# A decoder layer on eight cores: the fourth part of x issued by ScalarE's queue

### What does this kernel compute?

```python
def reference(x, c, w_ada, b_ada, norm1_g, w_in, b_in, ...):
    ada = jax.nn.silu(c) @ w_ada[l] + b_ada[l]
    sh1, sc1, g1, sh2, sc2, g2 = jnp.split(ada, 6, axis=-1)
    h = _rmsnorm(x, norm1_g[l]) * (1.0 + sc1[:, None]) + sh1[:, None]
    z = h @ w_in[l] + b_in[l]
    ...                                  # mLSTM heads and sparse attention from z
    x = x + g1[:, None] * y
    h2 = _rmsnorm(x, norm2_g[l]) * (1.0 + sc2[:, None]) + sh2[:, None]
    x = x + g2[:, None] * _peer(h2, ...) # 8 heads x 16 experts per token, rows gathered from HBM
    return _rmsnorm(x, final_g)
```

### What does the change do?

SyncE issues three parts of x where it issued four. ScalarE's queue issues the fourth part between its two small loads. The semaphore and the waits for it are as they were.

```diff
@@ -343,7 +343,7 @@
         @block.sync
         def _(sp):
-            for k in range(4):
+            for k in range(3):
                 sp.dma_start(x[:, 2 * k:2 * k + 2, :], x_in[:, 2 * k:2 * k + 2, :]).then_inc(S(f"xq_in{k}"), 16)
...
@@ -557,6 +557,7 @@
             own = Steps(act, S("act_own"))
             A = act.activation
             act.dma_start(row_src[:, :], rows_in[:, 0:R_G2]).then_inc(S("row_in"), 16)
+            act.dma_start(x[:, 6:, :], x_in[:, 6:, :]).then_inc(S("xq_in3"), 16)
             act.dma_start(cols[:, :], cols_in).then_inc(S("cols_in"), 16)
             for k in (2, 3):
                 act.wait_ge(S(f"xq_in{k // 2}"), 16)
```

### Where does the old version spend its time?

How to read it: one execution, slowest core, us unless ns; L and a number is a source line. 1 busy time by engine, 2 the same in 40 slices (tenths; PEclk the granted TensorE clock), 3 DMA queues, 4 the chain that set the end, 5 groups by cost and what they waited for, 6 DMA issues and landing times.

```text
span 367.1 us, 4619 instructions; the slowest of 8 cores (364.1 to 367.1 us)
## 1 busy us (share of the span) xinstructions
PE 271.7 (74%) x1583; PEld 167.1 (46%) x1583; DVE 233.1 (63%) x551; ACT 148.4 (40%) x378; POOL 101.5 (28%) x110
## 2 busy tenths in 40 slices
PE   6799989998999999739648567098554356665764
PEld 2566656676678757628424233053221232222332
DVE  2688888499998584953993436943448944343453
ACT  1732324695965802303753314332322432222243
POOL 2000000175870000272336432044432072342000
PEclk9999999999999999976878698679855585555899
DMA  7999999999999999999999999999999999999980
GB/s 166 304 338 326 335 337 333 334 338 316 328 337 334 332 321 339 332 326 336 327 347 337 333 336 328 340 330 335 334 339 337 341 342 327 311 350 336 325 287 33
DMA packets 18314, 117.35 MB, mean 320 GB/s; under 512 B 2162, under 2 KB 2162, under 8 KB 6514
## 3 DMA queue, kind: packets, MB, share of 16 engines
q0 software_dynamic: 9648, 67.11, 54.2%
q1 hardware_dynamic: 8498, 49.88, 41.5%
q10 hardware_dynamic: 146, 0.07, 0.1%
HBM read 116.80 MB, written 0.26 MB: 319 GB/s over the span
## 4 chain that ended last, share of the span: by engine, by line
DMA 42%; PE 32%; DVE 11%; ACT 5%; issue 4%; another core or an unknown queue 3%; POOL 2%; SPq 0%; POOLq 0%; DVEq 0%; ACTq 0%
DMA ring<-in_experts,expert 15%; DMA ring_more<-in_experts,expert 8%; DMA ring<-in_experts,half_row 8%; DMA wa_raw<-in_w_a 4%; DMA ada_raw<-in_ada 4%; PE bank L1244 4%; PE bank L1645 3%; PE bank L1245 3%; PE bank L1246 3%; DMA wqo_raw<-in_w_qo 3%; PE bank L1443 2%; PE bank L1290 2%; PE bank L1313 2%; DVE dot_junk L1212 1%
## 5 line engine op out<-in xcount | busy, mean ns | idle before, releaser
L1645 PE MATMUL bank<-ring,diag 128*64 128x256 f32 x352 | 63.3, 498 | 48.3 <-ACT diag L802 45.3
L1212 DVE CUSTOM_DVE_ANT_0 dot_junk<-ring,h_tok 128x1024 f32<-128x1024 f32 x44 | 53.1, 1224 | 53.6 <-DMA ring<-in_experts,expert 50.1
L1645 PEld LDWEIGHTS bank<-ring,diag 128*64 128x64 f32 x352 | 33.0, 174 | 82.7 <-issue 78.7
L541 POOL DMA_INDIRECT ring<-in_experts,expert x41 | 45.9, 1119 | 69.3 <-PE bank L1645 55.0
L1645 PE MATMUL bank<-ring_more,diag 128*64 128x256 f32 x160 | 31.5, 518 | 24.1 <-ACT diag L802 24.1
L798 ACT ACTIVATE gelu<-dots 128x1 f32<-128x1 f32 x64 | 12.8, 200 | 88.9 <-DVE dots L1212 85.9
L1212 DVE CUSTOM_DVE_ANT_0 dot_junk<-ring_more,h_tok 128x1024 f32<-128x1024 f32 x20 | 24.3, 1225 | 26.1 <-DMA ring_more<-in_experts,expert 25.9
L1645 PEld LDWEIGHTS bank<-ring_more,diag 128*64 128x64 f32 x160 | 15.6, 182 | 40.6 <-issue 39.3
L491 POOL TENSOR_TENSOR wv_lo<-wv_raw,wv_hi 128x512 fp32r<-128x512 f32 x8 | 11.4, 1436 | 72.7 <-DVE score L931 68.3
L541 POOL DMA_INDIRECT ring_more<-in_experts,expert x20 | 19.0, 949 | 40.6 <-PE bank L1645 32.9
L802 ACT ACTIVATE diag<-half_sum,coef 128x64 f32<-128x64 f32 x64 | 22.3, 348 | 12.1 <-PE bank L1645 9.8
(11 more groups left out here) (314 smaller groups left out, 506.1 us busy)
## 6 DMA issues: line engine op xcount, KB each, us to landing
ada_raw<-in_ada SPq DMA_DIRECT2D x8, 1024.0 KB, 19.0
wa_raw<-in_w_a SPq DMA_DIRECT2D x8, 872.0 KB, 14.6
ada_early<-in_ada SPq DMA_DIRECT2D x6, 1024.0 KB, 19.6
wqo_raw<-in_w_qo SPq DMA_DIRECT2D x8, 512.0 KB, 10.6
wout<-in_wout SPq DMA_DIRECT2D x4, 1024.0 KB, 15.7
wq<-in_wq SPq DMA_DIRECT2D x4, 1024.0 KB, 19.9
wg<-in_g SPq DMA_DIRECT2D x4, 1024.0 KB
x<-in_x SPq DMA_DIRECT2D x4, 512.0 KB, 8.4
```

Source lines behind the costliest of these rows:

```text
L541: pool.indirect_dma_start(out=ring_slot(n), out_offset=None, in_=experts, in_offset=bass.IndirectOffsetOnAxis(ap=expert[:, pair, k:k + 1], ...
L1212: V.tensor_tensor_reduce(out=dot_junk[:, n % 2, :], in0=ring_slot(n)[:, 0:D], in1=h2_tok[:, :], scale=1.0, scalar=0.0, op0=ALU.mult, op1=A ...
L1645: ins = mm(y_bank[k][below(half), 0:D // 4], diag[:, n % 2, :], v[:, c], start=(n == 0), stop=(n == SLOTS - 1))
```

### What were the times without the change?

| | |
|---|---|
| time, median of 3 runs | 368.34 us (367.62 to 369.43) |
| the profiled execution's own time | 369.26 us |
| its span on the slowest core (core 4) | 367.1 us (cores: 364.1 to 367.1) |
| PE, DVE, ACT, POOL busy | 74%, 63%, 40%, 28% |
| DMA | 117.35 MB, mean 320 GB/s |
| queue of SyncE (q1) | 8498 packets, 49.88 MB, 41.5% of 16 engines' span |
| queue of ScalarE's loads (q10) | 146 packets, 0.07 MB, 0.1% |
| granted TensorE clock, median of a die | 0.837 and 0.839 |

### What happened to the run time?

About level: a run takes 0.47% more time than it did.

| | before | after |
|---|---|---|
| time, median of 6 runs each | 368.23 us (367.54 to 369.43) | 370.28 us (368.46 to 371.16) |
| ratio after to before | | 1.0047, 95% interval 1.0027 to 1.0067 |
| profiled execution: time, span of the slowest core | 369.26 us, 367.1 us (core 4) | 368.46 us, 366.3 us (core 0) |
| first normalised block on VectorE (`scaled`), median of the 8 cores | 20.7 us | 22.4 us |

A forecast was written before the change was run, and what follows sets the result against it. It took the first ada pair to bound the start and DMA traffic (366.7 of 367.1 us span) the whole; minus 0.6 to plus 0.5 us at the start, mostly absorbed, gave no change: 368.4 us, range 367.0 to 370.0.

The forecast's parts named there:

- The first ada pair bounds the start: Kernel start: waits run through this pair, landing at 16.83 us; it lands at most 0.6 us earlier, probably near 16.8 us.
- The columns land near 12 us: ScalarE's queue: constant columns behind 512 KB of x land near 12 us, not 9.5 us; silu slips by some tenths.
- VectorE's 1.04 us of idle time before its first product: VectorE before its first product on the ada pair, at 16.97 us: this idleness takes up the silu's slip.
- The strongest way to slower: Columns after 14 us hold silu and last square 2 us or more, delaying buffer release and loads: about 370.3 us; slower 0.12.
- What follows hides small shifts: After the start: small shifts either way are hidden, as the next long wait is for a queue filled ahead.
- the load of wa_raw: Next long wait after the start: 14.99 us from issue to landing, DMA engines 9 tenths busy; not a late issue.
- 117.35 MB at a mean of 320 GB/s: Whole kernel: bytes moved at the mean rate make 366.7 us of its 367.1 us span.

### Why the prediction missed by a little: no change forecast, 1.7 us lost

The forecast was 368.4 us with a range of 367.0 to 370.0 us; measured were 370.28 us, against 368.23 us before, and a ratio of 1.0047. The direction was called "no change", and the time ended just above the range.

**The main cause** is the order within ScalarE's queue. The 512 KB of x stand ahead of the small constant columns, which land at 13.8 us and not near 9.5 us. ScalarE, in program order, runs its silu of c and its last square behind them, and the root of the mean and the first normalised block follow: 22.4 us and not 20.7 us. With the two issues swapped, so that the columns go first and x still uses both queues, the slowest span was 367.80 us, against 370.00 us with the change and 368.25 us before, on the same chip (mean spans of the eight cores: 366.24, 367.89 and 366.67 us). With the columns alone held back in the kernel before, the slowest span rose by 3.05 and 6.15 us for first blocks 4.0 and 7.9 us later.

**A second cause** lies behind the last instruction, and is nearly as large. The time beyond the slowest core's span was 2.16 us before and 3.07 us with the change on that chip. It stayed at 2.99 us with the columns first, and was 2.13 us where the columns moved to SyncE's queue, so that each engine issued as many loads as before while x kept its two queues. So neither the late columns nor x on ScalarE's queue makes it by itself; what is left is the issue added to ScalarE's program or the one taken from SyncE's. In the kernels with that issue a 16 KB block of instructions is loaded 2.0 to 2.4 us after the last instruction on two to four of the cores, for 0.9 to 1.8 us. In the one profiled execution where the slowest core was among them the time exceeded the span by 3.8 us, in the other three by 2.0 to 2.2 us. That the end waits for this block is an inference from this agreement. It also fits that the long remainder does not come in every run: with ScalarE's last square moved ahead of the silu of c, and the same issues as the change, only 2 of 8 runs had it. Which of the two programs decides was not separated.

Point by point:

- *The first ada pair bounds the start, and can land 0.6 us earlier at most.* True before the change on the slowest core; on four of the eight cores VectorE waited 0.2 us or less for it. After the change the pair is issued at 2.19 us, but its first product ran at 17.90 us with no wait for it: the pair had stopped being the bound.
- *The columns land near 12 us, the silu slips by some tenths, and VectorE's 1.04 us of idle time before its first product takes that up.* This step failed, by its size and by the room it counted on. The columns landed at 13.8 us on core 0 and the silu ran at 13.82 us; on core 4 it ran at 13.61 us, against 11.77 us before. The last square ended at 17.0 us on core 0, where it ended at 15.0 us on core 4 before. And the delay did not go through the first product. It went through the last square, TensorE's sum of the squares and the mean that VectorE forms from it. On that way the room was 0.4 us (sum ended at 17.71 us, taken up at 18.12 us on core 4 before), and there was none on cores 1, 2, 5 and 6. 2.0 us less 0.4 us gives the 1.6 to 1.7 us by which the mean (19.79 us, not 18.12 us) and the first block came later.
- *The strongest way to slower is this delay with the columns after 14 us, 370.3 us in all.* This was the mechanism of the larger part, and it was given too little weight. That its 370.3 us meets the measured 370.28 us is partly luck: it knew nothing of the loss behind the last instruction.
- *What follows hides small shifts, since the load of wa_raw comes from a queue filled ahead.* Only in part. At the last block of the first projection TensorE was level again in this pair of profiles (61.5 us before and 61.6 us after, medians of the cores). In the other profile of the change it stood at 62.2 us, and with the columns held back, the first block 4.0 and 7.9 us later, at 64.2 and 67.9 us: 1.3 and 1.6 us were absorbed there and the rest went on. With the columns ahead of x it stood at 62.1 us, no earlier than in that other profile of the change, so single profiles do not resolve there what a delay of a microsecond does. In the end 0.4 to 0.8 of the delay reached the spans. The first gather was 0.8 us later after the change, but that is no measure of this delay: from 62 to 100 us the mean granted clock was 0.92 to 0.94 on cores 0 to 3, where TensorE was busy for all of this stretch and for 41.5 to 42.0 us of the 42 us before it. On these cores the gather came late (151.1 to 153.5 us); on cores 4 to 7, with the clock at 1.00, it came at 148.7 to 150.4 us, and before at 148.5 to 151.3 us on all cores. How a start 1.6 us late becomes 1.2 us of mean span is therefore not traced stage by stage; it is measured at both ends, and the swap of the two issues shows the cause.
- *117.35 MB at a mean of 320 GB/s are 366.7 us of the 367.1 us span.* This holds by construction, as the mean rate is the bytes over the span, whatever limits the kernel. It gave no reason to think that a late start would be absorbed, and DMA engines that are 9 tenths busy did not mean that compute time ahead of them was free.
- *The time is the span of the slowest core plus a constant.* Not said, but assumed by summing inside the span. The 0.9 us beyond it fell outside everything that was looked at.

The Trainium skill, "DMA: Bandwidth & Descriptors", section "Queues, rings and completion order", says that each DMA engine takes the queues in turn and the work of one ring in order. The trace agrees with the order: small columns behind x took 10.9 to 12.0 us to land and ahead of it 6.9 to 8.1 us, with x itself then taking 9.4 to 14.2 us and not 7.5 to 10.5 us.

### What carries over to other kernels?

A small load that an in-order engine needs early should not stand behind a bulk load in its queue. Here the bulk load saved SyncE an issue of 0.54 us and made ScalarE's silu about 2 us late. Moving the small load ahead is no free repair either: directly ahead of x on ScalarE's queue it left the time as before (ratio 1.0005), and at the head of SyncE's queue it made the first parts of x 3 us late (ratio 1.0027). No kernel tried here was shown to be faster than the one before.

When a delay is set against an engine's idle time, look first which of its inputs is delayed: the idle time before one instruction is no room for another input that comes in by another way. Before trusting busy DMA engines to absorb a late start, look at whether the chain between them runs through compute. Compare the time of an execution with its slowest span: if that difference moves, look at the instruction loads at the end.

### What was not expected of the hardware?

- The end of an execution seems to wait for code. With the change or with the columns ahead of x, the time exceeded the slowest span by either 1.9 to 2.2 us or 2.6 to 3.8 us, run by run; in the 26 comparable runs of the kernel before, on the same chip, it stayed at 1.9 to 2.3 us. The Trainium skill, "Runtime: NRT & Kernel Launch", section "Instruction fetch mechanics", says that instructions are refilled in 16 KiB blocks and that crossing a boundary is mostly hidden. The traces show such 16 KB blocks; the one behind the last instruction was, by the agreement told above, not hidden.
- A 63.5 KB load issued in the first 2 us took 2.2 to 3.0 us at the head of SyncE's queue, 6.9 to 8.4 us at the head of ScalarE's, behind an 8 KB row only and beside x on SyncE's, and 10.9 to 12.0 us behind a part of x.
- With x on two queues the cores differ more: ScalarE's first square, which waits for the second part of x, ran at 8.2 to 9.5 us before and at 8.2 to 11.0 us after.
